# Modulation rows of two feed-forwards: one by one at four places of a group, sums straight into the vector table

## What was changed

The pairs of rows with a copy out of `mod_acc` go. A row's sum is written straight into its column of the table `modv_l`. A Strassen group now has four places for rows: 1 at its start, 2 in the middle, 1 ahead of the adds, and 1 more after the sixth add in odd groups. Group 0 has 2 rows ahead of its second multiply and 1 after the input sums, group 1 has 1 behind its sixth output; both had 4. One of the four input sums is made earlier in group 0. In a Strassen group the first u comes ahead of the second S2, in `s_ffn2` too. Loads of rows are issued at four points of a group, up to three rows ahead of the rows used.

```diff
--- before.py
+++ after.py
@@ -207,7 +207,6 @@
     modv_b = [loaded[:, place[n]:place[n] + MOD1] for n in ("bmod", "edges")]
     c_cols = const("c_cols", [KC, 2])
     rms_t = const("rms_t", [T // 32])
-    mod_acc = const("mod_acc", [8])
     vec_a = const("vec_a", [3, KC, 2])
     vec_b = const("vec_b", [3, KC, 2])
     vec_g = const("vec_g", [3, KC, 2])
@@ -287,7 +286,6 @@
     x_landed, const_landed, late_landed = sem("x_landed"), sem("const_landed"), sem("late_landed")
     setup = sem("setup")
     c_landed, cact_ready = sem("c_landed"), sem("cact_ready")
-    mod_copied = sem("mod_copied")
 
     n_pair = sem("n_pair")
     n_sq, n_ss, n_turn, n_rms = sem("n_sq"), sem("n_ss"), sem("n_turn"), sem("n_rms")
@@ -460,15 +458,32 @@
         dve.wait_ge(first_mods, 1)
         link(dve, nc.vector.tensor_tensor(vec_b[:, 0, :, :], pairs(ps[:, 3, :]), both(bmod[:, 0:KC]), ALU.add))
 
-    def mod_group(dve, c, count, dst, where, i, n, number):
-
-        p = TAIL + c - MOD_TAIL
-        first = c - tail_chunk(c) + MOD_TAIL
-        dve.wait_ge(mod_copied, number)
-        for j in range(count):
-            mod_block(dve, p + j, [mod_acc[:, j:j + 1]], where, i, n)
-        dve.wait_ge(mod_ops, mod_ops_before(p + count) + i * n)
-        nc.vector.tensor_copy(dst[:, bass.ds(c - first + i * n, count)], mod_acc[:, 0:count]).then_inc(mod_copied, 1)
+    ROW_COUNT = MOD_LAST - MOD_TAIL
+
+    def rows_of(g):
+        return (0, 2, 0, 1) if g == 0 else (0, 0, 0, 1) if g == 1 else (1, 2, 1, g % 2)
+
+    def rows_until(g, place):
+        return sum(sum(rows_of(x)) for x in range(g)) + sum(rows_of(g)[:place + 1])
+
+    def tail_rows(dve, f, g, place):
+
+        if not f["mods"]:
+            return
+        end = rows_until(g, place)
+        for r in range(end - rows_of(g)[place], end):
+            c = f["mods"] + r
+            col = tail_chunk(c) - MOD_TAIL
+            mod_block(dve, TAIL + c - MOD_TAIL, [modv_a[0][:, col:col + 1]], dump[:])
+
+    def load_rows(sp, f, loaded_to, used_to):
+
+        if not f["mods"]:
+            return loaded_to
+        end = min(used_to + TAIL_SLOTS, ROW_COUNT)
+        for r in range(loaded_to, end):
+            load_mod(sp, TAIL + f["mods"] + r - MOD_TAIL)
+        return max(loaded_to, end)
 
     def mod_bias(dve, p_end, c0, c1, v, first):
 
@@ -1229,7 +1244,7 @@
         ks = slice(2 * j, 2 * j + 2)
         nc.gpsimd.tensor_tensor(full_in[:, ks, :], n_hi[:, ks, :].bitcast(F32), n_lo[:, ks, :].bitcast(F32), ALU.add).then_inc(in_full, 1)
 
-    def in_sums_dve(dve, f):
+    def in_sums_dve(dve, f, part):
 
         m = 8 * (f["index"] - 1)
 
@@ -1239,8 +1254,10 @@
         def out(i):
             return sum_f[i // 2][:, i % 2, :, :]
 
-        dve.wait_ge(in_full, m // 2 + 2)
-        nc.vector.tensor_tensor(out(0), quarter(0, 1), quarter(0, 0), ALU.subtract).then_inc(in_sums, 1)
+        if part == 0:
+            dve.wait_ge(in_full, m // 2 + 2)
+            nc.vector.tensor_tensor(out(0), quarter(0, 1), quarter(0, 0), ALU.subtract).then_inc(in_sums, 1)
+            return
         dve.wait_ge(in_full, m // 2 + 4)
         nc.vector.tensor_tensor(out(2), quarter(0, 1), quarter(1, 1), ALU.subtract).then_inc(in_sums, 1)
         dve.wait_ge(in_sums, m + 1)
@@ -1451,7 +1468,7 @@
         dve.wait_ge(u_c22, 2 * chunks_done(f, g, b) + 2)
         nc.vector.tensor_tensor(c_bank(b), c_bank(b), f["silu"][:, m % 2, :], ALU.mult).then_inc(sem(f["tag"] + "_hid"), 1)
 
-    def seven_dve(dve, f, c, g, mods):
+    def seven_dve(dve, f, c, g):
 
         out_ready, out_free = sem(f["out"] + "_out_ready"), sem(f["out"] + "_out_free")
 
@@ -1463,18 +1480,19 @@
             acc = f["y"][:, n, :]
             nc.vector.tensor_tensor(acc, acc, out_bank(f, 8 * g + n), ALU.add).then_inc(out_free, 1)
 
+        tail_rows(dve, f, g, 0)
+        seven_u(dve, f, g, 0)
         seven_s2(dve, f, c, g, 1)
-        seven_u(dve, f, g, 0)
         item_low_dve(dve, f, c, g, PARTS + S2)
         seven_s4(dve, f, c, g, 1)
         seven_c22(dve, f, g, 0)
-        mods(0)
+        tail_rows(dve, f, g, 1)
         seven_u(dve, f, g, 1)
         seven_third(dve, f, g, 0)
         seven_hidden(dve, f, g, 0)
         ffn_hidden_lo(dve, f, 2 * g + 1, 0)
         seven_c22(dve, f, g, 1)
-        mods(1)
+        tail_rows(dve, f, g, 2)
         dve.wait_ge(out_free, f["free0"] + CREDIT + 8 * g)
         for n in range(3):
             add(n)
@@ -1487,8 +1505,10 @@
         seven_third(dve, f, g, 1)
         add(4)
         seven_hidden(dve, f, g, 1)
-        for n in range(5, KC):
-            add(n)
+        add(5)
+        tail_rows(dve, f, g, 3)
+        add(6)
+        add(7)
         ffn_hidden_lo(dve, f, 2 * g + 2, 0)
 
     def down_pool(pool, f, c, g, b):
@@ -1827,8 +1847,6 @@
         nc.vector.tensor_tensor(w_lo[:, c % RING, :], raw[:, c % RING, :], w_hi[:, c % RING, :].bitcast(F32),
                                 ALU.subtract).then_inc(lo_ready, 1)
 
-    MOD_GROUPS = 2 * (NG - 1)
-
     def ffn_dve(dve, f, last_groups, beside=None):
         out_ready, out_free = sem(f["out"] + "_out_ready"), sem(f["out"] + "_out_free")
         if f["m"] == 0:
@@ -1841,35 +1859,28 @@
             beside(dve, -1, 1)
 
         def mods(g, part, group):
-            if f["mods"]:
-                m0, each, dst = f["mods"]
-                i, count = 0, each[part]
-                mod_group(dve, m0 + sum(each) * g + part * each[0], count, dst, dump[:], 0, 0,
-                          MOD_GROUPS * (f["index"] - 1) + 2 * g + part)
             if beside:
                 beside(dve, g, part)
 
         def step(c, d, group):
             g, gd = group[:2]
             if f["index"] > 0 and g >= FIRST_SEVEN:
-                seven_dve(dve, f, c, g, lambda part: mods(g, part, group))
+                seven_dve(dve, f, c, g)
                 return
             if f["split_on_dve"]:
                 split_lo_dve(dve, c + 4)
-            if f["index"] > 0 and g == FIRST_SEVEN - 1:
-                mods(g, 0, group)
             ffn_mult(dve, f, 2 * g + 1, 2 * gd, c, d)
             ffn_hidden_lo(dve, f, 2 * g + 1, 2 * gd)
             if f["split_on_dve"]:
                 split_lo_dve(dve, c + 5)
-            last_direct = f["index"] > 0 and g == FIRST_SEVEN - 1
+            first_direct, last_direct = (f["index"] > 0 and g == x for x in (0, FIRST_SEVEN - 1))
+            if first_direct:
+                in_sums_dve(dve, f, 0)
+                tail_rows(dve, f, g, 1)
             if last_direct:
                 in_sums_low(dve, f)
                 seven_s2(dve, f, c + 6, g + 1, 0)
-            else:
-                mods(g, 0, group)
-            if f["index"] > 0 and g == 0:
-                mods(g, 1, group)
+            mods(g, 0, group)
             ffn_mult(dve, f, 2 * g + 2, 2 * gd, c + 2, d)
             if f["held"]:
                 ffn_hidden_lo(dve, f, 2 * g + 2, 0)
@@ -1882,18 +1893,20 @@
                 else:
                     dve.wait_ge(w_used, c + 6 + d)
                 acc = f["y"][:, n, :]
-                if last_direct and n == 2:
+                if last_direct and n == 4:
                     item_low_dve(dve, f, c + 6, g + 1, S2)
                     seven_s4(dve, f, c + 6, g + 1, 0)
+                if last_direct and n == 6:
+                    tail_rows(dve, f, g, 3)
                 if g == 0:
                     ins = nc.vector.tensor_copy(acc, out_bank(f, 8 * g + n))
                 else:
                     ins = nc.vector.tensor_tensor(acc, acc, out_bank(f, 8 * g + n), ALU.add)
                 ins.then_inc(out_free, 1)
             ffn_hidden_lo(dve, f, 2 * g + 2, 2 * gd)
-            if f["index"] > 0 and g == 0:
-                in_sums_dve(dve, f)
-                return
+            if first_direct:
+                in_sums_dve(dve, f, 1)
+                tail_rows(dve, f, g, 3)
             mods(g, 1, group)
 
         ffn_groups(dve, f, step, lambda c, g: last_groups(dve, f, c, g))
@@ -3290,8 +3303,8 @@
         "sq", "ss", "turn", "rms", "qn", "up", "pads", "pool", "v_f", "v_t", "d_hi", "d_lo", "mix", "mix_hi", "mix_lo")})
     l1_in = dict(c0=FIRST["l1_in"], **in_both, out=sem("l1_in_out"))
     l0_ffn, l0_ffnc = ffn("l0_ffn", (h_hi, h_lo), y1), ffn("l0_ffnc", (h_hi, h_lo), yc_late, S, C)
-    l1_ffn = ffn("l1_ffn", (n_hi, n_lo), y1, mods=(MOD_TAIL, (2, 2), modv_a[0]))
-    s_ffn1 = ffn("s_ffn1", (n_hi, n_lo), y1, mods=(MOD_LAST, (2, 2), modv_a[0]))
+    l1_ffn = ffn("l1_ffn", (n_hi, n_lo), y1, mods=MOD_TAIL)
+    s_ffn1 = ffn("s_ffn1", (n_hi, n_lo), y1, mods=MOD_LAST)
     s_ffn2 = ffn("s_ffn2", (n_hi, n_lo), y1)
     out_stored, c_spread = sem("out_stored"), sem("c_spread")
     LATE = ["mask_in", "lru_wa_in", "lru_wx_in"]
@@ -3341,11 +3354,7 @@
         def ffn_stream(f):
 
             def mods(g, part, i):
-                if f["mods"]:
-                    m0, each, _ = f["mods"]
-                    for j in range(each[part]):
```

(12 more changed lines are left out.)

## What the kernel has to compute

```python
mod = (silu_c @ w_mod[l] + b_mod[l])[:, None, :]          # first block
sh_m, sc_m, gt_m, sh_f, sc_f, gt_f = jnp.split(mod, 6, axis=-1)
x = x + gt_f * rmsnorm(swiglu(h, w_ffn_in[l], w_ffn_out[l]), g_post_ffn[l])

mod = (c_act @ w_ada[l] + b_ada[l]).reshape(b, N_SUB, 3, D_MODEL)   # second block

def swiglu_2(h, w_gu, w_down):
    g, u = jnp.split(h @ w_gu, 2, axis=-1)
    return (jax.nn.silu(g) * u) @ w_down

def sandwich(x, fn, g_pre, g_post, shift, scale, gate, res_w):
    h = modulate_2(rmsnorm_2(x, g_pre), shift, scale)
    y = rmsnorm_2(fn(h), g_post)
    return x + res_w * gate[:, None, :] * y
```

## Where the time went without the edit

| | before |
|---|---|
| time, median of 3 | 2858.51 us |
| profiled execution: its own time, span | 2862.7 us, 2860.5 us |
| busy: TensorE, VectorE, ScalarE, GpSimd | 95%, 63%, 43%, 55% |
| granted TensorE clock, mean | 0.981 |
| row product on VectorE (L417, first tile group, x89) | 1967 ns mean, 1183 to 3415 |
| copy of two sums (L471, x40) | 1130 ns median, 168 to 2242 |
| landing of a row's load | 4.8 us median |
| TensorE waits in `s_ffn1` (1640 to 2060 us) for VectorE: y L1464, y L1889, y L1891, pair_u L1431, ffn_lo L1820 | 21.3, 3.4, 2.8, 3.0, 2.1 us |
| the same in `s_ffn2` (from 2450 us) | 0, 0, 0, 1.0, 0 us |

### Profiler output for the unedited kernel

One profiled execution on the slowest core, in us unless ns is written; L12 is line 12 of the kernel. 1 busy time (PEld: TensorE's weight loads), 2 busy tenths in 40 slices (PEclk: granted clock), 3 DMA queues, 4 the chain that ended last, 5 costly groups with the idle time before them and its releaser, 6 DMA issues. The chain is left out here.

```text
span 2860.5 us, 45036 instructions
## 1 busy us (share of the span) xinstructions
PE 2717.4 (95%) x17456; PEld 2420.6 (85%) x17456; DVE 1810.1 (63%) x2959; ACT 1234.8 (43%) x2261; POOL 1570.1 (55%) x994
## 2 busy tenths in 40 slices
PE   8989999999999999998998998999999999999998
PEld 6778888788999899877888877888877788889998
DVE  6788766676776688477777577766544532354554
ACT  3267432232554367334444433343454753334442
POOL 1333545454666433467887368887433344368784
PEclk8999999999999999999999999999999999999999
DMA  5323554443775322333444134444222223123321
GB/s 233 107 45 115 210 195 174 151 154 111 238 242 176 126 60 46 111 118 112 166 165 155 67 118 151 146 151 159 93 77 96 88 89 101 61 81 108 107 96 67
DMA packets 103920, 362.43 MB, mean 127 GB/s; under 512 B 12449, under 2 KB 14625, under 8 KB 102305
## 3 DMA queue, kind: packets, MB, share of 16 engines
q1 hardware_dynamic: 103714, 359.63, 36.9%
HBM read 338.61 MB, written 2.10 MB: 119 GB/s over the span
## 5 line engine op out<-in xcount | busy, mean ns | idle before, releaser
L334 POOL TENSOR_TENSOR w_lo<-raw,w_hi 128x1024 fp32r<-128x1024 f32 x277 | 704.4, 2549 | 717.6 <-ACT w_hi L328 655.8
L328 ACT ACTIVATE w_hi<-raw 128x1024 fp32r<-128x1024 f32 x285 | 297.9, 1055 | 516.2 <-PE ps L357 478.1
L1169 POOL TENSOR_TENSOR w_lo<-raw,w_hi 128x512 fp32r<-128x512 f32 x234 | 338.9, 1465 | 126.0 <-ACT w_hi L1153 125.5
L357 PE MATMUL ps<-h_hi,w_hi 128*128 128x512 f32 (+1 forms) x1096 | 362.9, 346 | 9.2 <-DVE h_lo L633 4.4
L357 PE MATMUL ps<-ffn_hi,w_hi 128*128 128x512 f32 (+1 forms) x868 | 318.2, 367 | 55.2 <-DVE y L1464 33.5
L357 PE MATMUL ps<-h_lo,w_hi 128*128 128x512 f32 (+1 forms) x1096 | 356.4, 340 | 0.0
L357 PE MATMUL ps<-h_hi,w_lo 128*128 128x512 f32 (+1 forms) x1096 | 356.1, 340 | 0.0
L357 PE MATMUL ps<-n_hi,w_hi 128*128 128x512 f32 (+1 forms) x976 | 340.7, 349 | 10.4 <-DVE n_lo L891 9.5
L357 PE MATMUL ps<-n_hi,w_lo 128*128 128x512 f32 (+1 forms) x976 | 329.3, 337 | 0.0
L357 PE MATMUL ps<-n_lo,w_hi 128*128 128x512 f32 (+1 forms) x976 | 329.2, 337 | 0.0
L357 PE MATMUL ps<-ffn_lo,w_hi 128*128 128x512 f32 (+1 forms) x868 | 314.8, 363 | 0.0
(11 more groups left out here) (397 smaller groups left out, 7022.4 us busy)
## 6 DMA issues: line engine op xcount, KB each, us to landing
raw<-w_stream SPq DMA_DIRECT2D x441, 512.0 KB, 3.3
modraw<-mod_stream SPq DMA_DIRECT2D x102, 512.0 KB, 4.7
mod_extra<-mod_stream SPq DMA_DIRECT2D x74, 512.0 KB, 4.8
mod_pair<-mod_first SPq DMA_DIRECT2D x7, 1024.0 KB, 12.5
l_qs<-l_q_hi SPq DMA_DIRECT2D x32, 128.0 KB, 2.3
l_qs<-l_q_lo SPq DMA_DIRECT2D x32, 128.0 KB, 2.3
l_qs<-l_q_hi SPq DMA_DIRECT2D x16, 192.0 KB, 2.9
l_qs<-l_q_lo SPq DMA_DIRECT2D x16, 192.0 KB, 3.5
```

The costliest lines, as they stand in the source:

```text
L328: nc.scalar.activation(w_hi[:, c % RING, :], raw[:, c % RING, :], ACT.Copy).then_inc(hi_ready, 1)
L334: nc.gpsimd.tensor_tensor(w_lo[:, c % RING, :], raw[:, c % RING, :], w_hi[:, c % RING, :].bitcast(F32), ALU.subtract).then_inc(lo_ready, 1)
L357: mm = nc.tensor.matmul(out, w[a], x[b][:, off:off + n], start=first and i == 0, stop=last and i == 2)
L1169: ins = nc.gpsimd.tensor_tensor(lo, item_raw(c, k), hi.bitcast(F32), ALU.subtract)
```

## A guess before measuring

The prediction took TensorE to set the time, with VectorE sometimes holding it. From 2858.5 us it took off 67 - 18 + 12 = 61 us, giving 2797 us, with a range of 2775 to 2832.

## Timing with the edit

New time over old: 0.9762, so faster.

The kernel after takes 2790.18 us (median of 4, 2787.68 to 2790.66), and the kernel before 2858.56 us beside it: 68.4 us less, ratio 0.9762 with a 95% interval of 0.9745 to 0.9779. Its profiled execution has a span of 2788.9 us, 71.6 less than before.

What follows compares the result with a forecast made beforehand.

Steps and rivals of the forecast that it cites:

- Its mechanism: Ahead of each Strassen group's first output add, the change takes away at least 3.2 us, more than TensorE's wait of 2.65.
- its largest term: Strassen groups of the two feed-forwards with rows: the 67 us that rows cost there, about 44 of it add waits, return.
- two rows and a copy ahead of the first add: VectorE work ahead of the first output add: 2.08 us a row, 1.10 the copy; TensorE has waited 2.65 us.
- the late loads of rows: Ahead of the first output add: rows would be loaded further ahead; no size given separately.
- The term for new waits in the middle: Before a Strassen group's output products: some groups wait 1 to 2 us, taken as 1.1 a group, 18 us lost.
- The term for the direct groups: Two direct groups and first Strassen group: VectorE waits of 3.4, 2.8 and 3.0 us return about 6 a stage, 12 together.
- The way to the other side: Every group's start: rows stretched to 3.4 us hold the chain, wait 4.5 for 4.2, about 2865 us; slower had chance 0.06.

## Looking back

### Why the prediction was right, and which terms were off

The main cause of the gain is that VectorE reaches the first output add of each Strassen group in time. Before, TensorE waited 43.7 us in sixteen such places, and the groups of the two feed-forwards took 67 us more than those of the feed-forward without rows; after, these waits are gone and the groups give back 65.4 of the 71.6 us between the profiled spans (68.4 us between the measured times). The forecast of 2797 us, faster, in 2775 to 2832, stands beside 2790.18. Its mechanism and its largest term held; its two smaller terms did not, and that they missed in opposite ways is luck.

**What held the adds.** The prediction named two rows and a copy ahead of the first add, and gave the late loads of rows a clause. The runs weigh them: in the kernel before, the copy taken out alone gave 26.4 us, the loads of each second pair alone issued one weight block earlier 16.6, both together 50.0, all with the rows in their old pairs. In the kernel after, moving one row from the group's start back ahead of the adds cost about 9. So of the parts tried alone, the spread of the rows, the visible part of the change, is the smallest. With both single edits the Strassen groups still took 18.2 us more than after the change; the moved row explains 7.4 of them, and how the rest divides between the earlier first u, loads still further ahead and the extra row after the sixth add stays open. The load waits were there to be read before: 45.3 us of VectorE idle behind loads, 32.5 of them ahead of the adds.

**The price of a wait.** The prediction took the 67 us from the feed-forward without rows, not the 43.7 us of waits alone, and this gave the size of its main term. TensorE's windows in the kernel before, around one wait of 2.65 us (columns: window and its length, busy time, instructions, granted clock, DMA share, GB/s):

```profile
1774.00:1778.00 4.00, 2.40 (x11) 1.00 0.72 289
1778.00:1782.00 4.00, 2.95 (x8) 0.60 0.00 0
1782.00:1786.00 4.00, 4.00 (x29) 0.97 0.00 0
```

The mean clock of 0.60 there says that much of those 4 us ran at the lower level of 1.2 GHz, and right behind the wait matmuls start 0.43 us apart instead of 0.23. So a stall costs its own length and slower matmuls behind it. The same windows over the Strassen groups of the three feed-forwards:

```profile
1301.00:1576.00 275.00, 248.82 (x1705) 0.99 0.43 155
1714.00:1996.00 282.00, 255.55 (x1706) 0.96 0.42 152
2568.00:2812.00 244.00, 242.97 (x1700) 1.00 0.32 104
```

TensorE is idle for 26.2 and 26.5 us in the first two and 1.0 in the third, about 50 us more in all, and busy for 18 us more with the same work. The prediction put all of the 67 us beyond the 44 of add waits down to slower matmuls; some 7 of them were other waits, most of all one of 3.0 us for the first u in each feed-forward, where the one without rows has 1.0.

**The term for new waits in the middle was too large.** The prediction took off 18 us, 1.1 us a group, because the row at the group's start would delay the chain of u, third sum, silu and low half behind it, which it gave about half a microsecond of spare time. Measured: the groups take 245.2 and 245.3 us beside 243.8 in the feed-forward without rows, so 2.9 us in all, and the only waits left there are 1.7 us for the first u and 0.2 us for a low part of GpSimd's in each feed-forward. The row at the start pushed nothing back that counts: in one group of `s_ffn1` after, the low half ends at 1761.83 us and the output products start at 1762.71, 0.88 us later; in one before it was 1806.71 and 1807.58, 0.87 us. The copies that left the middle took 1.13 or 1.14 us each, and 12.7 us of the load waits stood there, together 1.9 us a group, as much as a row takes; that they paid for the new row is argued from these sizes, as no run adds the row alone.

**The term for the direct groups missed too.** The prediction expected 12 us back from waits for VectorE of 3.4, 2.8 and 3.0 us in each feed-forward, the first two in groups 0 and 1, the last at the first u. The last stands inside the Strassen groups, so it was in the 67 us already and was counted twice:

```profile
1310.04 0.39 PE L1285 MATMUL ps<-n_hi,w_hi 128*128 128x256 f32 x1 [2.95 <-DVE pair_u L1431]
```

Measured: the stretches ahead of the Strassen groups gave 2.8 and 1.6 us. Fewer rows beside the input sums did shorten VectorE's work, but the new order of loads made a wait of its own: a row load in group 1 waits for the row behind the input sums, and the next weight blocks stand behind it in the sync engine's program. TensorE waits 4.3 and 4.8 us there. With that row load put behind the weight blocks the kernel took 2777.05 us, 13 us less, and the two stretches gave 11.3 and 9.2 us against the kernel before. So more was to be had there than the 12 us of the prediction, and the held load, which it does not mention, took most of it. Of the two misses, one was 15 us too pessimistic and the other 8 too optimistic; what remains is the 7 us between the 61 us forecast and the 68.4 measured.

**The way to the other side**, a slower kernel of about 2865 us, asked for rows of 3.4 us at the start of every group. The 72 rows of the Strassen groups took 1.94 us on average after the change and 2.39 at most; those of 3.2 and 3.4 us stayed in group 0, where GpSimd splits whole weight blocks.

### What to carry to other kernels

When an in-order engine reaches a handover late, list everything that stands ahead of it, small copies and landing waits too, and price a stall of TensorE by a twin stage without it rather than by the wait alone. When loads share one issuing program, look for what stands behind each wait: here one load that was not urgent and waited for compute held the weight loads behind it, at a cost of 13 us. Letting only the first weight load pass it bought nothing measurable (2788.16 us beside 2790.18); all those of the group had to pass.

### What the runs showed of the hardware

A copy of two elements a partition is not small beside GpSimd. Of the forty copies of the kernel before, 35 took 1.10 to 2.24 us, and each of them began while a GpSimd instruction was under way; the other five took 0.17 us and found GpSimd idle. VectorE's and GpSimd's timelines in two groups:

```profile
1777.31 1.10 DVE L471 COPY modv_l<-mod_acc 128x2 f32<-128x2 f32 x1
...
1884.44 0.17 DVE L471 COPY modv_l<-mod_acc 128x2 f32<-128x2 f32 x1
```

```profile
1776.14 2.24 POOL L1169 TENSOR_TENSOR spare_lo<-raw,spare_hi 128x512 fp32r<-128x512 f32 x1
...
1882.05 1.26 POOL L1169 TENSOR_TENSOR w_lo<-raw,w_hi 128x512 fp32r<-128x512 f32 x1
```

The long copy ends at 1778.41, GpSimd's instruction under way at 1778.38; the short one found GpSimd idle since 1883.31. The forty copies took 44.4 us. The Trainium skill, page "SBUF — State Buffer", section "Who interferes with whom", says that a VectorE instruction in one of its two-port modes contends with GpSimd, that "Whoever issues first gets the shared pair for the whole instruction" while the other is blocked fully, and that `copy` can enter such a mode. The end times above agree with that, 0.03 us apart; in which mode the copy ran, the trace does not show.

The read of a row's sum (`DVE_READ_ACCUMULATOR2_ANT`), which in the kernel after goes straight into the table, takes 0.07 to 0.08 us for all 80 rows of the two feed-forwards. In the kernel before it took as long, also beside a busy GpSimd: the one at 1777.19 us took 0.08 us, inside the GpSimd instruction of 1776.14 to 1778.38. The reads stood in both kernels, so dropping the copies put nothing in their place.
